# Gates and conv input of a hybrid layer: seven block products with channels on partitions in place of eight

### Which function is being tuned?

```python
xn = rms_norm(h, g_mix)
q, k, v, gate_b, gate_c, u = split(xn @ w_in, 6)        # 1024 columns each
attn_out = diff_attention(q, k, v, ...)                 # 8 heads, two softmaxes, chunk mask
cu = gate_c * u
z = gate_b * (causal_conv3(cu, conv_w) + conv_b)        # depthwise over tokens
conv_out = rms_norm per 128-channel group of z
h = h + concat([attn_out, conv_out]) @ w_o
h = h + hierarchical_moe(rms_norm(h), ...)              # 32 experts, top 2 in one of 4 groups
h = h + sigmoid(rms_norm(h) @ w_gate) * (p @ w_ple)
```

### Which lines change?

b, c and u become six blocks of 512 channels (`b0, c0, u0, b1, c1, u1`), each by seven block products over halves of the rows, the channels and the tokens. The weights are laid out for it on the host. VectorE forms the weight sums (`g_right`) in three buffers and merges each block (`g_merge`); GpSimd forms the token sums again from the normalised x (`x_s`). Seven products of 256 columns fill three and a half banks of a rotation of six. Attention starts with the first block and takes one unit per weight unit; the dense ring has five slots. Some expert loads are issued during the output projection, and some waits and evacuations in the q, k, v stage are moved by a step.

```diff
-DENSE_RING = 8
+DENSE_RING = 5
...
-CHUNKS = (("b_c", 3072, 1536), ("c_u", 4608, 1536))
+G_BLOCKS = ("b0", "c0", "u0", "b1", "c1", "u1")
...
-        oT = xn[:, 1, :].rearrange("p (k s) -> p k s", k=HEADS)
-        x_t = [ring[:, 12, :].rearrange("p (j n) -> p j n", j=4), ring[:, 13, :].rearrange("p (j n) -> p j n", j=4),
-               work[:, 0:2048].rearrange("p (j n) -> p j n", j=4)]
+        oT = ring[:, 6, :].rearrange("p (k s) -> p k s", k=HEADS)
+        x_t = [ring[:, slot, :].rearrange("p (j n) -> p j n", j=4) for slot in (12, 13, 5)]
+        g_t = [ring[:, slot, :].rearrange("p (a j n) -> p a j n", a=2, j=4) for slot in (12, 13, 5)]
...
-        v = ring[:, 8, :].rearrange("p (t n) -> p t n", t=T)
-        gate_b = ring[:, 9, :].rearrange("p (g s) -> p g s", g=GROUPS)
-        gate_c = ring[:, 10, :].rearrange("p (g s) -> p g s", g=GROUPS)
+        v = ring[:, 6, :].rearrange("p (t n) -> p t n", t=T)
+        gate_b = ring[:, 8, :].rearrange("p (g s) -> p g s", g=GROUPS)
+        gate_c = ring[:, 7, :].rearrange("p (g s) -> p g s", g=GROUPS)
         z = gate_c
-        cu = ring[:, 11, :].rearrange("p (g s) -> p g s", g=GROUPS)
+        cu = xn[:, 1, :].rearrange("p (g s) -> p g s", g=GROUPS)
...
+        def g_bank(blk, p):
+
+            return (4 * blk + ENDS.index(p) // 2) % 6
...
+                sp.dma_start(ring[:, slot, :], dense_source(name, k)).then_inc(dense_in[slot], 16)
+                if i == X_UNITS + G_UNITS + DENSE_RING - 1:
+                    sp.wait_ge(s_bcu_p, 7 * len(G_BLOCKS))
+                    sp.wait_ge(s_bcu_c, 4 * len(G_BLOCKS))
+                    for u in (10, 12):
+                        load_moe(0, u, moe_in)
+                if i == X_UNITS + G_UNITS + DENSE_RING + 5:
+                    sp.wait_ge(s_zsq, 4)
+                    load_moe(0, 8, moe_in)
+            for u in (0, 2, 4, 6, 14):
...
-            for k in range(KT):
-                x_step_used(pool, 16 + k // 2)
-                nc.gpsimd.tensor_tensor(xT[:, k, :], xT[:, k, :], x_rstd[:], ALU.mult).then_inc(s_xT_n, 1)
+            for b in range(8):
+                x_step_used(pool, 16 + b)
+                for k in (2 * b, 2 * b + 1):
+                    nc.gpsimd.tensor_tensor(xT[:, k, :], xT[:, k, :], x_rstd[:], ALU.mult).then_inc(s_xT_n, 1)
+                a11, a12 = xT[:, 2 * b, 0:P], xT[:, 2 * b + 1, 0:P]
+                a21, a22 = xT[:, 2 * b, P:S], xT[:, 2 * b + 1, P:S]
+                pool.wait_ge(s_xT_n, 2 * b + 2)
+                nc.gpsimd.tensor_tensor(x_s[:, 0, b, :], a21, a22, ALU.add).then_inc(s_bcu_s, 1)
+                nc.gpsimd.tensor_tensor(x_s[:, 2, b, :], a11, a21, ALU.subtract).then_inc(s_bcu_s, 1)
+                pool.wait_ge(s_bcu_s, 4 * b + 1)
+                nc.gpsimd.tensor_tensor(x_s[:, 1, b, :], x_s[:, 0, b, :], a11, ALU.subtract).then_inc(s_bcu_s, 1)
+                pool.wait_ge(s_bcu_s, 4 * b + 3)
+                nc.gpsimd.tensor_tensor(x_s[:, 3, b, :], a12, x_s[:, 1, b, :], ALU.subtract).then_inc(s_bcu_s, 1)
...
+            def g_first(blk):
+
+                if blk:
+                    act.wait_ge(s_bcu_c, 4 * blk)
+                else:
+                    act.wait_ge(s_x_c, 12)
+                act.wait_ge(s_bcu_p, bank_ended(blk, 1))
+                nc.scalar.activation(x_u[:, 0, 0:256], ps[:, g_bank(blk, 1), 0:256], ACT.Copy).then_inc(s_bcu_p1, 1)
...
+            def g_right(n):
+
+                i = X_UNITS + n
+                slot = i % DENSE_RING
+                dve.wait_ge(dense_in[slot], 16 * (i // DENSE_RING + 1))
+                dense_used(dve, i - 3)
+                unit = ring[:, slot, :]
+                rows, t = unit.rearrange("p (a k n) -> p a k n", a=2, k=2), g_t[(i + 2) % 3]
+                first = unit.rearrange("p (a m) -> p a m", a=2)[:, :, 0:512].rearrange("p a (k n) -> p a k n", k=2)
+                nc.vector.tensor_tensor(t[:, :, 0:2, :], rows[:, :, :, 256:512], first, ALU.subtract).then_inc(s_bcu_t, 1)
+                dve.wait_ge(s_bcu_t, 3 * n + 1)
+                nc.vector.tensor_tensor(t[:, :, 2, :], rows[:, :, 1, 256:512], t[:, :, 0, :], ALU.subtract).then_inc(s_bcu_t, 1)
+                dve.wait_ge(s_bcu_t, 3 * n + 2)
+                nc.vector.tensor_tensor(t[:, :, 3, :], t[:, :, 2, :], rows[:, :, 1, 0:256], ALU.subtract).then_inc(s_bcu_t, 1)
+
+            def g_merge(blk):
+
+                u = [x_u[:, j, 0:256].rearrange("p (c n) -> p c n", c=2) for j in range(4)]
+                dst, half = (gate_b, gate_c, cu)[blk % 3], blk // 3
+
+                def product(p):
+                    dve.wait_ge(s_bcu_p, bank_ended(blk, p))
+                    c0 = ENDS.index(p) % 2 * 256
+                    return ps[:, g_bank(blk, p), c0:c0 + 256].rearrange("p (c n) -> p c n", c=2)
+
+                def to(t, c):
+                    return dst[:, 4 * half + 2 * c:4 * half + 2 * c + 2, t * P:(t + 1) * P]
+                dve.wait_ge(s_bcu_p1, blk + 1)
+                link(nc.vector.tensor_tensor(u[1], product(6), u[0], ALU.add))
+                nc.vector.tensor_tensor(to(0, 0), product(2), u[0], ALU.add).then_inc(s_bcu_c, 1)
+                link(nc.vector.tensor_tensor(u[2], product(7), u[1], ALU.add))
+                link(nc.vector.tensor_tensor(u[3], product(5), u[1], ALU.add))
+                nc.vector.tensor_tensor(to(1, 1), product(5), u[2], ALU.add).then_inc(s_bcu_c, 1)
+                nc.vector.tensor_tensor(to(0, 1), product(3), u[3], ALU.add).then_inc(s_bcu_c, 1)
+                nc.vector.tensor_tensor(to(1, 0), u[2], product(4), ALU.subtract).then_inc(s_bcu_c, 1)
+                if blk % 3 == 2:
+                    dve.wait_ge(s_bcu_c, 4 * blk + 4)
+                    groups = slice(4 * half, 4 * half + 4)
+                    nc.vector.tensor_tensor(cu[:, groups, :], cu[:, groups, :], gate_c[:, groups, :], ALU.mult).then_inc(s_cu, 1)
...
+            g_right(0)
+            qkT_evac(7)
+            x_merge(2, v)
+            g_right(1)
+            g_right(2)
+            dve.wait_ge(s_bias_ready, 1)
+            for u in range(G_UNITS):
+                if u % 4 == 3:
+                    g_merge(u // 4)
+                if u < UNITS:
+                    logits(u)
+                if 1 <= u < UNITS + 1:
+                    turned(u - 1)
+                if 3 <= u < UNITS + 3:
+                    if u >= 4:
+                        dve.wait_ge(s_o_ss, u - 3)
+                    o_square(u - 3)
+                if u >= OT_UNIT:
+                    oT_evac(u - OT_UNIT)
+                if u + 3 < G_UNITS:
+                    g_right(u + 3)
+                if u < UNITS:
+                    weights(u)
+                if u == OT_UNIT - 2:
+                    o_norm()
+                if u in (OT_UNIT, OT_UNIT + 1):
+                    dve.wait_ge(s_side, side_at["v", UNITS - 1])
+                    dve.wait_ge(s_cu, 1)
+                    conv(u - OT_UNIT)
+            dve.wait_ge(s_cu, 2)
+            for m in range(2, 4):
                 conv(m)
-                conv_norm(m - 1)
+                conv_norm(m - 2)
+            conv_norm(2)
...
+            def g_operands(p, blk, k2):
+
+                i, r = X_UNITS + 4 * blk + k2 // 2, k2 % 2
+                rows, t = as_rows(i % DENSE_RING, 4), g_t[(i + 2) % 3]
+                return {1: (rows[:, 2 * r, 0:256], xT[:, 2 * k2, 0:P]),
+                        2: (rows[:, 2 * r + 1, 0:256], xT[:, 2 * k2 + 1, 0:P]),
+                        3: (rows[:, 2 * r + 1, 256:512], x_s[:, 3, k2, :]),
+                        4: (t[:, r, 3, :], xT[:, 2 * k2 + 1, P:S]),
+                        5: (t[:, r, 0, :], x_s[:, 0, k2, :]),
+                        6: (t[:, r, 2, :], x_s[:, 1, k2, :]),
+                        7: (t[:, r, 1, :], x_s[:, 2, k2, :])}[p]
+
+            def g_bank_free(blk, j):
+
+                if blk == 0:
+                    pe.wait_ge(s_x_c, 8 + (1, 2, 2, 3)[j])
+                elif blk == 1 and j == 0:
+                    pe.wait_ge(s_x_c, 12)
+                elif blk == 1 and j == 1:
                     pe.wait_ge(s_qkT, 12)
+                elif j < 2:
+                    pe.wait_ge(s_bcu_c, 4 * (blk - 2) + j + 3)
                 else:
-                    pe.wait_ge(s_ev, 4 + b + 1)
-
-            for ci, (name, _, ncols) in enumerate(CHUNKS):
-                blocks = ncols // P
-                for k in range(KT):
-                    n = (ci + 1) * KT + k
-                    slot = dense_arrived(pe, name, k)
-                    if name == "b_c":
-                        pe.wait_ge(s_xT_n, k + 1)
-                    w = ring[:, slot, :]
-                    for j in range(blocks):
-                        if j == blocks // 2:
-                            side_early(n)
-                        if k == 0 and j % 2 == 0:
-                            free_bank(name, j // 2)
-
-                        m = nc.tensor.matmul(ps[:, j // 2, j % 2 * S:(j % 2 + 1) * S], w[:, j * P:(j + 1) * P], xT[:, k, :],
```

(199 more changed lines are left out.)

15 lines of the change are left out of this document (3 added, 12 removed).

### What did one profiled run look like?

How to read it: one execution, slowest core, us unless ns; L and a number is a source line. 1 busy time by engine, 2 the same in 40 slices (tenths; PEclk the granted TensorE clock), 3 DMA queues, 4 the chain that set the end, 5 groups by cost and what they waited for, 6 DMA issues and landing times.

```text
span 1527.9 us, 20126 instructions
## 1 busy us (share of the span) xinstructions
PE 1489.7 (98%) x8418; PEld 880.6 (58%) x8418; DVE 442.1 (29%) x800; ACT 199.8 (13%) x371; POOL 16.3 (1%) x27
## 2 busy tenths in 40 slices
PE   8999999999999999999999999999999999998997
PEld 3444788885445745755755655655655655654443
DVE  7577344107203111112112112021121120120774
ACT  1300212000004011011011011011011011000310
POOL 0003000000000000000000000000000000000000
PEclk9999999999999999999999999999999999999999
DMA  9834344554337899999999999999999999999630
GB/s 391 298 129 165 124 124 124 179 179 165 138 129 288 360 429 427 429 427 428 429 428 429 428 429 428 426 427 427 430 427 429 428 429 428 426 428 424 264 138 28
DMA packets 45369, 499.07 MB, mean 327 GB/s; under 512 B 4968, under 2 KB 7176, under 8 KB 13064
## 3 DMA queue, kind: packets, MB, share of 16 engines
q1 hardware_dynamic: 42336, 492.85, 78.7%
q10 hardware_dynamic: 2984, 5.52, 1.2%
HBM read 494.68 MB, written 3.67 MB: 326 GB/s over the span
## 4 chain that ended last, share of the span: by engine, by line
PE 86%; DMA 9%; ACTq 2%; DVE 2%; issue 1%; ACT 0%; SPq 0%; DVEq 0%
PE ps L1563 23%; PE ps L1584 14%; PE ps L1400 11%; PE ps L1517 8%; PE ps L1439 7%; PE ps L1351 7%; PE ps L1656 6%; PE ps L1545 6%; DMA xa<-in_moe 4%; DMA ring<-in_moe 4%; ACTq L528 1%; PE ps L1273 1%; PE ps L1219 0%; PE ps L1573 0%; DMA ring<-in_w_qkv 0%
## 5 line engine op out<-in xcount | busy, mean ns | idle before, releaser
L1563 PE MATMUL ps<-ring,xa 128*64 128x256 f32 x3584 | 395.2, 381 | 4.8 <-DMA ring<-in_moe 4.8
L1563 PEld LDWEIGHTS ps<-ring,xa 128*64 128x64 f32 x3584 | 256.1, 138 | 138.1 <-DMA ring<-in_moe 7.5
L1584 PE MATMUL ps<-ring,work 128*64 128x512 f32 x896 | 196.2, 594 | 1.5 <-DMA ring<-in_moe 1.0
L1400 PE MATMUL ps<-xa,ring 128*128 128x256 f32 x768 | 173.8, 382 | 3.1 <-ACT ring L574 3.1
L1119 DVE TENSOR_TENSOR h<-ps,h 128x512 f32<-128x512 f32 x128 | 88.5, 692 | 248.2 <-PE ps L1545 248.2
L1400 PEld LDWEIGHTS ps<-xa,ring 128*128 128x128 f32 x768 | 144.1, 191 | 22.7 <-issue 3.9
L1112 DVE TENSOR_TENSOR work<-ps,work 128x256 f32<-128x256 f32 x32 | 13.6, 425 | 428.4 <-PE ps L1563 428.4
L1584 PEld LDWEIGHTS ps<-ring,work 128*64 128x64 f32 x896 | 63.1, 137 | 122.5 <-issue 117.8
L1517 PE MATMUL ps<-work,xn 128*128 128x128 f32 x1024 | 120.9, 276 | 0.0
L1517 PEld LDWEIGHTS ps<-work,xn 128*128 128x128 f32 x1024 | 116.8, 192 | 6.2 <-issue 6.2
L1545 PE MATMUL ps<-bias,work 128*128 128x512 f32 x256 | 114.8, 599 | 0.0
(11 more groups left out here) (234 smaller groups left out, 929.9 us busy)
## 6 DMA issues: line engine op xcount, KB each, us to landing
ring<-in_moe SPq DMA_DIRECT2D x168, 2048.0 KB, 24.9
xa<-in_moe SPq DMA_DIRECT2D x24, 2048.0 KB, 27.9
ring<-in_w_qkv SPq DMA_DIRECT2D x24, 1024.0 KB, 11.2
ring<-in_w_in SPq DMA_DIRECT2D x32, 768.0 KB, 4.3
ring<-in_wo SPq DMA_DIRECT2D x16, 1024.0 KB, 4.8
ring<-in_gate SPq DMA_DIRECT2D x16, 1024.0 KB, 18.9
xa<-in_xT SPq DMA_DIRECT2D x4, 512.0 KB, 8.3
h<-in_x SPq DMA_DIRECT2D x2, 1024.0 KB, 21.9
```

The source lines that it names most:

```text
L1400: m = nc.tensor.matmul(ps[:, j // 2, j % 2 * S:(j % 2 + 1) * S], w[:, j * P:(j + 1) * P], xT[:, k, :], start=(k == 0 and j % 2 == 0), stop ...
L1563: m = nc.tensor.matmul(ps[SLOTS * half:SLOTS * (half + 1), 2 + 2 * e + w, 0:SUB], xg[:, k, SLOTS * e:SLOTS * (e + 1)], rows[:, kk, SUB * h ...
L1584: m = nc.tensor.matmul(ps[SLOTS * e:SLOTS * (e + 1), 4 + c, :], hidT[:, e, k % 2, SLOTS * (k // 2):SLOTS * (k // 2 + 1)], rows[e][:, k, :] ...
```

### What were the times without the change?

| | |
|---|---|
| median of 3 runs | 1531.02 us (1530.6 to 1531.31) |
| profiled execution, its own time | 1529.66 us |
| span of the profile | 1527.9 us |
| TensorE (PE) busy | 1489.7 us, 98% |
| VectorE (DVE) busy | 442.1 us, 29% |
| ScalarE (ACT) busy | 199.8 us, 13% |
| GpSimd (POOL) busy | 16.3 us, 1% |
| chain that ended last | PE 86%, DMA 9%, ACTq 2%, DVE 2%, issue 1% |
| DMA | 499.07 MB, mean 327 GB/s; 424 to 430 GB/s through nearly all of the expert stage |
| granted TensorE clock | 0.995 of full speed |

### What was expected?

TensorE was taken to set the pace where the change acts. Products 15.9 plus waits 3.5 minus 2 for VectorE gave 17.4 us, so 1531.0 becomes 1513.6 us, between 1507 and 1524.

### Faster or slower?

Change in run time: -1.7%.

The changed kernel took 1504.64 us (median of 4 runs, 1503.2 to 1505.22) beside 1530.81 us for the kernel before; the ratio is 0.9829, 95% interval 0.9812 to 0.9846. Its profiled execution took 1504.69 us, with a span of 1503.0 us.

A forecast was written before the change was run, and what follows sets the result against it.

The forecast's parts named there:

- The main cause: In the b, c, u stage, 672 products of 128 columns replace 384 of 256 on TensorE: 165.8 to 149.9 us, 15.9 less.
- the size of the early waits: TensorE's waits on the bank evacuation and on the turned q, counted together as 3.5 us gained.
- the wait for a bank in the middle of the stage: TensorE's 3.1 us wait on the bank evacuation amid b, c, u should go, since six banks rotate and blocks merge early.
- the wait for the turned q: TensorE's 1.6 us wait for the turned q should shrink; counted within 3.5 us for both waits.
- The charge for VectorE: In attention steps with a merge, the attention weights may come late; 2 us taken back from the gain.
- The reckoning of a narrow fit: Beside attention, VectorE needs some 6.5 us in a TensorE step of about 7.2 us, so it fits narrowly.
- The experts' stage: Keeps its length: the weight ring is full when the experts start, and its refill follows TensorE's first releases.
- the expert loads issued during the output projection: Expert loads issued early only fill the weight ring sooner; they were given nothing.

### Why the time fell by 26 us and the forecast said 17

**The main cause was right.** Of the 26.2 us, 15.7 come from fewer columns through TensorE in the stage of b, c and u. The forecast was that 384 products of 256 columns at 0.432 us give way to 672 of 128 columns at 0.223 us, 15.9 us of TensorE's path, the second price taken from the expert gather. With every early wait already mended in the old kernel, the time was 1521.4 us, and the b, c, u stage took 186.0 us; in the changed kernel, which adds the seven products, it was 1504.6 us and 170.3 us. That is 15.7 us in the stage of the 16.8 us between the two. Giving back an eighth product, 96 more of 128 columns, cost 21.3 us where 96 x 0.223 is 21.4. TensorE sets the pace of the stage, column for column.

**The step that failed is the size of the early waits**: the wait for a bank in the middle of the stage and the wait for the turned q were put at 3.5 us together. Mending the early waits alone in the old kernel brought 9.5 us (1530.9 to 1521.4; 8.6 us between the spans of the two traces). Three things were in it.

- The wait of 3.1 us for a bank in the middle of the stage was priced by its idle time. Evacuating the banks ahead of the last exponentials, alone, brought 4.65 us (interval 2.1 to 5.2), and in the traces the stage became 5.0 us shorter. The old trace has the rest: granted clock 0.62 for the 4.5 us behind the wait, twelve records in 4.51 us for 2.59. That average lies between half and full clock, so part of the stretch ran at 1.2 GHz, after TensorE had stood idle; before it the clock was 1.00. The Trainium skill ("TensorE: Matmul & The Clock Gate", Part 1: The HAM clock gate) says that the throttled state of 1.2 GHz is the default and that activity releases it to 2.4 GHz; by that rule such a wait costs more than itself, and this trace agrees, with 5.0 us for 3.1.
- The turns of q and k were given the 0.4 us left of the sum. The waits read 1.6 and 0.9 us; moving the turns took 3.4 us off the time between two medians, and 3.0 us in the traces: from the bias product in the first block (ended at 23.8 us) to the end of q, k, v (163.1 us) it is 139.3 us with the turns in the old place, and 136.3 with all mended (22.7 to 159.05 us).
- The change also moves the write of the bias table, 1.5 MB on ScalarE's queue, from ahead of the small lambda rows to behind the first block. The forecast gave that no price. With the write ahead, the issue of the rows held ScalarE's program for 21.3 us (0.35 us in the changed kernel) and the rows landed 41.8 us after it began, against 7.8 us; VectorE's first merge and TensorE came late by it. Moved alone, on top of the evacuation edit, it brought 1.5 us between the medians (1526.3 to 1524.8), but only 0.65 us when each is set against its own runs of the kernel before. In the traces it is 1.0 us against the kernel before and 2.5 us against the one with the evacuation edit. So it is there, and its size is not pinned down. The Trainium skill ("DMA: Bandwidth & Descriptors", Queues, rings and completion order) says that a queue's descriptors are consumed in ring order on each DMA engine; the two landing times agree with that.

**The charge for VectorE was not paid.** The forecast took back 2 us because the attention weights would come late in the steps with a merge. They were not: TensorE waits for nothing in the stage, and VectorE was busy 5.2 to 6.1 us a step where 6.5 were reckoned. The reckoning of a narrow fit was sound, though. With 1.27 us more of VectorE in each unit the kernel took 1515.1 us, 10.4 more, with waits of 0.8 to 2.6 us at the turn of the attention weights. The true margin is less than that 1.3 us a step.

**The experts' stage** kept its length, 928.4 and 928.5 us from gather to gate, as forecast. The reason was half right: the weight ring is full when the experts start, but in the changed kernel it is full thanks to the expert loads issued during the output projection, which were given nothing. Without them the time was 1507.1 us, 2.4 more, and this stage took 930.9 us. That they make up for the dense ring of five slots is the reading of the code; no run had another ring size.

**Sum:** 15.7 us of products, 9.5 us of early waits, and 1.0 us that is left of the 26.2; the traces show 1.4 us of that kind behind the last VectorE instruction (4.3 us to the end of the span before, 2.9 after). SyncE's wait for the output store reads 3.5 us before and 2.1 after; what makes it shorter stays open. The forecast had 17.4 us; 6.0 more from the waits, 2.0 from the charge for VectorE, 1.0 from the end and 0.2 less from the products give the 26.2.

### What carries over to other kernels?

Price a replaced matmul shape by a group of that very shape elsewhere in the same profile; it gave 15.9 us against 15.7. Price a wait of the limiting engine by the time of the instructions behind it too, and look at the granted clock there. Price every moved line of a diff, among them a transfer's place in its queue and what its issue holds up on the engine that issues it, and when a ring shrinks, look at what starts later because of it.

### What did the hardware show that was not expected?

- An idle time of 3.1 us on TensorE was followed by 4.5 us at a granted clock of 0.62 and cost 1.9 us more. In the run with VectorE's difference made twice, the idle time of 2.6 us lay in a stretch of 20 us with a granted clock of 0.92 (about 1.6 us lost, an estimate); behind those of 0.8 and 0.8 us at 200 and 231 us the clock was 1.00.
- A 146 KB load right behind a 1.5 MB write on ScalarE's queue took 21.3 us to issue, and ScalarE did nothing else meanwhile; without the write ahead it took 0.35 us.
- The same code took 1526.4 to 1532.9 us in the 31 runs of the kernel before that stood beside the experiments. With only the evacuation moved, ten runs took 1525.2 to 1527.3 us, and with all early waits mended five took 1521.1 to 1522.1. So most of the spread went with the evacuation wait; what made it is not shown. In three traces with the old turns of q and k, the first product of b, c, u began at 162.6, 163.1 and 165.0 us; with the new ones, in five traces, at 158.7 to 159.9 us.
- The end of the span lies 2.9 us behind the last VectorE instruction in the four traces of the changed kernel and its variants, and 4.2 to 4.4 us in the four of the kernel before and its variants. The store is the same code.
